# Token tiles moved 64 bytes further along SBUF in a float32 matmul kernel

### What is the reference?

```python
for i in range(2):                                    # first block
    h = h + 0.5 * rms_norm(swiglu(rms_norm(h, g[0]), w_gate_up[i, 0], w_down[i, 0]), g[1])
    h = h + rms_norm(mixer(rms_norm(h, g[2])), g[3])  # short conv, then gated delta rule
    h = h + 0.5 * rms_norm(swiglu(rms_norm(h, g[4]), w_gate_up[i, 1], w_down[i, 1]), g[5])
u = _rms_norm(h, norm_mix) @ w_in                     # second block: sparse attention + RWKV-7
x = h + (gates[:, :, 0] * (o_nsa @ proj_nsa) + gates[:, :, 1] * (o_rwkv @ proj_rwkv)) @ w_out
x = x + _conv_ffn(_rms_norm(x, norm_ffn), ffn_up, ffn_conv, ffn_down)
# swiglu: gate, up = split(x @ w_gate_up); (silu(gate) * up) @ w_down, inner width 2816
```

### Which lines change?

A buffer of 16 float32 values per partition, which nothing reads or writes, is allocated in front of `xhl`. All tensors are allocated one after the other, so `xhl`, the slab with `hh` and `hl`, the residual `res`, `work`, the gains, the constants, the scratch arena and everything carved out of these begin 64 bytes later. `raw`, `low` and `high` lie in front of the gap and stay. No instruction, wait or transfer is added or taken away.

```diff
         low = [at(f"low{i}", [P, ROWS * GW], raw_at + i * ROWS * GW * 4, F32R) for i in range(RAWS)]
         high = [sb(f"high{i}", [P, ROWS * GW], F32R) for i in range(HIGHS)]
+        sb("xhl_gap", [P, 16])
         xhl = sb("xhl", [P, DC, 2, SEQ], F32R)
         xh, xl = xhl[:, :, 0, :], xhl[:, :, 1, :]
         slab_at = nc.sbuf_base
```

### What did one profiled run look like?

The page is one execution under the profiler, slowest core; times in us unless marked ns, Lnnn a source line. Parts: engine busy times, 40 slices in busy tenths (PEclk is TensorE's granted clock), DMA queues, the critical chain, the costliest instruction groups (busy, mean ns, idle before and its releaser), DMA issues.

```text
span 1607.3 us, 27808 instructions
## 1 busy us (share of the span) xinstructions
PE 1590.6 (99%) x11143; PEld 1348.8 (84%) x11143; DVE 1046.0 (65%) x1600; ACT 906.1 (56%) x1383; POOL 268.8 (17%) x233
## 2 busy tenths in 40 slices
PE   9999999999999999999999999999999999999999
PEld 7888888888888888887777888888887787799997
DVE  6665576766556664588766566655657855869873
ACT  6565455655546654596555456554557632566652
POOL 2221001122101220024031001220040200014320
PEclk9999999999999999999999999999999999999999
DMA  8665565666556666553222347666453312556552
GB/s 281 191 190 186 188 202 177 190 185 193 189 180 206 187 190 192 186 158 96 89 80 93 105 144 224 191 190 196 145 174 118 93 29 93 163 178 184 184 184 92
DMA packets 209250, 261.90 MB, mean 163 GB/s; under 512 B 21803, under 2 KB 145122, under 8 KB 209122
## 3 DMA queue, kind: packets, MB, share of 16 engines
q1 hardware_dynamic: 208834, 259.60, 51.7%
q10 hardware_dynamic: 288, 0.52, 0.1%
HBM read 259.01 MB, written 1.05 MB: 162 GB/s over the span
## 4 chain that ended last, share of the span: by engine, by line
PE 91%; DVE 5%; ACT 2%; issue 1%; DMA 0%; SPq 0%; POOL 0%; DVEq 0%; ACTq 0%
PE acc L491 14%; PE acc L493 13%; PE acc L492 13%; PE acc L524 9%; PE acc L530 6%; PE aux L524 5%; PE tr L524 5%; PE tr L530 3%; PE aux L530 3%; DVE low L464 1%; PE acc L527 1%; PE acc L526 1%; PE aux L491 1%; ACT high L454 1%; PE aux L493 1%
## 5 line engine op out<-in xcount | busy, mean ns | idle before, releaser
L464 DVE TENSOR_TENSOR low<-raw,high 128x1024 fp32r<-128x1024 f32 (+1 forms) x488 | 591.7, 1224 | 346.3 <-ACT high L454 345.5
L454 ACT ACTIVATE high<-raw 128x1024 fp32r<-128x1024 f32 (+1 forms) x488 | 507.8, 1049 | 336.4 <-PE acc L493 170.6
L524 PE MATMUL acc<-xhl,high 128*128 128x512 f32 x640 | 201.3, 396 | 0.0
L491 PE MATMUL acc<-high,xhl 128*128 128x512 f32 (+2 forms) x464 | 190.4, 410 | 1.3 <-DVE low L464 0.5
L491 PE MATMUL acc<-high,hh 128*128 128x512 f32 x472 | 184.9, 392 | 0.0
L493 PE MATMUL acc<-high,hl 128*128 128x512 f32 x472 | 183.8, 389 | 0.0
L492 PE MATMUL acc<-low,hh 128*128 128x512 f32 x472 | 183.7, 389 | 0.0
L493 PE MATMUL acc<-high,xhl 128*128 128x512 f32 (+2 forms) x464 | 178.7, 385 | 0.0
L492 PE MATMUL acc<-low,xhl 128*128 128x512 f32 (+2 forms) x464 | 177.9, 383 | 0.0
L530 PEld LDWEIGHTS acc<-xhl,low 128*128 128x128 f32 x800 | 145.2, 189 | 28.3
L530 PE MATMUL acc<-xhl,low 128*128 128x256 f32 x800 | 158.0, 279 | 0.0
(11 more groups left out here) (526 smaller groups left out, 2734.1 us busy)
## 6 DMA issues: line engine op xcount, KB each, us to landing
raw<-in_ffn_w_gate_up SPq DMA_DIRECT2D x350, 256.0 KB, 3.1
raw<-in_ffn_w_down SPq DMA_DIRECT2D x176, 256.0 KB, 3.0
raw<-in_gdn_w_in SPq DMA_DIRECT2D x96, 256.0 KB, 3.0
raw<-in_ffn_up SPq DMA_DIRECT2D x88, 256.0 KB, 3.1
raw<-in_w_in SPq DMA_DIRECT2D x72, 256.0 KB, 2.9
raw<-in_sc_w_in SPq DMA_DIRECT2D x48, 256.0 KB, 3.1
raw<-in_ffn_down SPq DMA_DIRECT2D x44, 256.0 KB, 2.9
raw<-in_gdn_w_out SPq DMA_DIRECT2D x32, 256.0 KB, 2.9
```

The lines of the kernel that those rows point to most:

```text
L454: nc.scalar.activation(high[t % HIGHS][:, 0:n], raw[t % RAWS][:, 0:n], ACT.Copy).then_inc(high_ready, 1)
L464: nc.vector.tensor_tensor(low[t % RAWS][:, 0:n], raw[t % RAWS][:, 0:n], high[t % HIGHS][:, 0:n].bitcast(F32), ALU.subtract).then_inc(low_r ...
L491: nc.tensor.matmul(o, a, wh, start=(k0 + kk == 0), stop=False)
L524: nc.tensor.matmul(o, high[t % HIGHS][:, cols], xhl[:, k0 + kk, :, :].rearrange("p two t -> p (two t)"), start=(k0 + kk == 0), stop=False)
```

### How long did it take before?

| | value |
|---|---|
| device time, median | 1608.88 us |
| profiled execution, span | 1607.3 us |
| TensorE matmul busy | 1590.6 us (99%) |
| TensorE weight load busy | 1348.8 us (84%) |
| VectorE busy | 1046.0 us (65%) |
| ScalarE busy | 906.1 us (56%) |
| GpSimd busy | 268.8 us (17%) |
| share of TensorE in the chain that ended last | 91% |
| HBM traffic over the span | 162 GB/s |

### What did the forecast say?

The prediction took TensorE to bound the kernel, busy for 1590.6 of 1607.3 us. With a fixed excess per matmul that the shift leaves alone, it summed 1608.9 + 0 = 1609 us, range 1600 to 1615 us.

### What happened to the run time?

Change in run time: +0.56%.

The kernel takes 1617.99 us (median of 2 runs, 1617.73 to 1618.24) against 1608.88 us before. The ratio is 1.0056, 95% interval 1.0039 to 1.0072: slower by 9.1 us, a little over half a per cent. The profiled execution spans 1616.0 us, 8.7 us more than before.

A forecast was written before the change was run, and what follows sets the result against it.

The forecast's parts named there:

- Only a change in the time of a matmul can count here: TensorE, busy 1590.6 of 1607.3 us: only a changed time of a matmul or its weight load can count.
- The time above the bare streaming time is a fixed cost of each matmul, because it is alike in both forms: Large matmuls, stationary tokens or stationary weights: 13 to 15 ns excess each, taken as fixed, not made by the address.
- The sum: zero: Whole kernel: the change adds 0 to 1608.9 us, giving 1609 us; chance of staying within 2% 0.88.
- The rival that was faster: Some 7000 large matmuls: shift removes up to 14 ns each, about 95 us, to near 1515 us; faster by over 2%: 0.08.
- The rival that was slower: 3520 matmuls streaming xhl: 14 ns more each, together 49 us, so 1658 us; slower by over 2%: 0.04.
- Waits and other engines have slack: Outside TensorE's matmuls: waits, transfers and other engines' work keep their number and order, and have slack.

### Why was the prediction wrong?

The prediction was no change: 1609 us, with 1600 to 1615 us as its range. Measured were 1618.0 us, 9.1 us more.

The main cause is the distance in SBUF between the two operands of a matmul, the token tile and the weight tile, taken modulo 512 bytes. The 64-byte gap changed it from 0 to 64 for nearly all the large matmuls, on the engine that is busy for 99% of the time. With both tiles at distance 0 the kernel takes 1608.9 us, with the token tiles 64 bytes off 1618.0 us. When everything including the weights was moved 64 bytes, so that the distance was 0 again, it took 1609.1 us, and with the tokens moved by 512 bytes also 1609.1 us. The starts of the operands by themselves do not explain it: with token tiles stationary, moving the tokens by 64 bytes added 6.2 ns a matmul, moving the weights by 64 bytes (and the tokens by 1024, two whole steps of 512) added 2.8 ns, and moving both by 64 added nothing.

- **Only a change in the time of a matmul can count here.** Right. The 8.7 us more of the span are 8.2 us more of TensorE's busy time; VectorE, ScalarE and GpSimd stayed within 1.4 us of their busy times, and the number of instructions is the same.
- **The time above the bare streaming time is a fixed cost of each matmul, because it is alike in both forms.** This is the step that failed, twice over. First, it was not alike. The prediction took 213 ns as the bare time of 512 columns, counting one column a cycle at 2.4 GHz, the upper level of the clock, which was granted throughout; no matmul here ran at that pace. With stationary tokens the matmuls started 227 ns apart, 14 ns more. With stationary weights the prediction averaged over two matmuls of 512 columns and two of 256 and got 15 ns; apart, they started 233 and 116 ns from each other, so the excess was 20 ns for 512 columns and about 10 ns for 256. Second, being alike would have proved nothing: both forms were at the same distance, 0 modulo 512 bytes, so comparing them could not show whether the distance mattered. At 64 bytes the first form went to 233 ns and the second to 229 ns.
- **The sum: zero.** It should have been +16.4 us for 3335 matmuls that stream weights past token tiles, and -6.3 us for 3520 that stream `xhl` past stationary weights, with -1.4 us from the rest. That leaves 8.7 us. The second term takes back more than a third of the first, which is one reason why 2% more time in those 3335 matmuls shows as half a per cent. The range ended 3 us short of 1618.0 us; it left no room for even a fifth of the 49 us at which the prediction itself had priced its way to slower.
- **The rival that was faster: the two reads meet at equal positions, and moving them apart takes away up to 14 ns from 7000 matmuls.** It had the right quantity, the distance, and the wrong sign for the larger group. Equal positions are the best of the five distances tried for stationary tokens (means over all matmuls with `hh` or `hl` stationary, waits included: 228.1 ns at 0, 234.2 at 32, 234.3 at 64, 233.6 at 128, 230.9 at -64). For streaming `xhl` they are the worst of the five (233.3, 228.3, 229.3, 231.3 and 231.1 ns), but the gain is 2 to 5 ns and not 14.
- **The rival that was slower: streaming `xhl` from its new start costs 14 ns more.** Wrong role. Streaming `xhl` became cheaper by 4 ns over 512 columns and by 2 ns over 256 in the `high` matmuls, and stayed the same in the `low` ones; the loss is where the tokens are stationary.
- **Waits and other engines have slack.** Right. The waits for remainder tiles in the first 16 us grew from 1.8 to 3.4 us, but TensorE had reached them sooner; the matmul behind the last of them started only 0.1 us later. The work of the other engines does not explain the loss either: in the matmuls of the down products that stream `low`, the mean distance is 227.0 ns before and 233.2 ns after where no other engine worked meanwhile, and 228 and 233 ns where VectorE and ScalarE both did.

The Trainium skill, "TensorE: Matmul & The Clock Gate", section "Step-by-step: what each phase is for", says that TensorE has two independent read ports, one for the streaming and one for the stationary operand. The port count can't be seen in a trace; but the two reads are not independent in time here, since moving both tiles by 64 bytes left the 227 ns, while moving the tokens alone made it 233 ns and moving the weights against them 230 ns (means without waits). "SBUF — State Buffer" of the Trainium skill, section "SBUF: two separate sides", says that on the engine side only the port pair of VectorE and GpSimd causes contention. The trace agrees that other engines hardly disturb TensorE (228 ns with VectorE and ScalarE at work, 227 ns without), and no run here shows what inside the memory makes the distance count.

What stays open: which reads meet, and so why the distance counts at all. With only the low half of the hidden values moved by 64 bytes, 8.5 ns more passed after the start of the matmul that has it stationary (226.8 to 235.3 ns), but 1.6 and 2.1 ns more after the two others, although their own operands were where they had been. A rule that gives 235.3, 229.3 and 228.6 ns, and that makes -64 bytes differ from +64 (231 against 234 ns), was not found.

### What carries over to other kernels?

In a kernel that keeps TensorE busy all the time, the placement of its two operands is a parameter of its own, worth up to 0.7% here (1608.9 to 1620.5 us over the distances tried), and any new buffer in front of one of them changes it: keep inserted buffers a multiple of 512 bytes (512 itself was free here), or move both operands together, before crediting a time to the change that brought the buffer. Compare start to start by kind of matmul before and after: one kind may gain what another loses, and the total hides both. An excess that is alike in two kinds of matmul speaks for a fixed cost only if the kinds differ in the quantity in question, and only if it is taken for each size by itself: an average over two sizes hid a difference of 6 ns here.

### What did the runs show of the hardware that was not expected?

- The time of a float32 matmul of 512 columns depends on the distance between its operands in SBUF: 228 ns from start to start at 0 and at 512 bytes, 231 to 234 ns at 32, 64, 128 and -64 bytes, with the `hh` and `hl` tiles stationary.
- The sign turns with the roles of the operands: with stationary weights and streaming `xhl`, 233.3 ns at 0 and at 512 bytes and 228.3 to 231.3 ns at the other distances.
- A step of 32 bytes is enough for the full effect (1618.2 us, against 1618.0 us at 64 bytes), and the profile does not show it as idle time of TensorE: the weight loads keep their 188 ns, and it is the starts of the matmuls that lie further apart.
